# Convolution LayerNorm: chunk sums by VectorE and GpSimd, one TensorE product per statistic

### What is the reference?

```
def layernorm(x, g, b):
    mu = mean(x, axis=-1); xc = x - mu
    return xc * rsqrt(mean(xc * xc, axis=-1) + EPS) * g + b

def conv_branch(u_ext, w_dw, b_dw, g_ln, b_ln, w_out):
    c = depthwise_conv(u_ext, w_dw, width=31)      # 512 channels
    return silu(layernorm(c + b_dw, g_ln, b_ln)) @ w_out
```

### Which lines change?

VectorE adds the four chunks into `sq[:, 0]`, ahead of the bit search, and TensorE makes the three products once on that sum. ScalarE squares the centred chunks into two buffers, GpSimd adds each into the first, in three adds that stand between its own low-part subtractions, and TensorE again makes three products. ScalarE waits for GpSimd's adds before it writes the second buffer again.

```diff
--- before.py
+++ after.py
@@ -1941,6 +1941,7 @@
         acc = m.cT
         sq = m.room[:, R_C:R_C + 2 * NT].rearrange("p (s n) -> p s n", s=2)
         s_mean, s_cent = m.sem("conv_mean"), m.sem("conv_centered")
+        s_added, sq_added = m.sem("conv_chunks_added"), m.sem("conv_squares_added")
         rstd = sq[:, 0, :]
         sum_spans = [(SEQ, NS), (0, 512), (512, 512)]
         sums = [m.B[5], m.B[6], m.B[7]]
@@ -2022,8 +2023,14 @@
             pool.wait_ge(m.score_dots, NSTEPS + 1)
             nc.gpsimd.iota(within[:, :], [[1, PAGE]], base=0, channel_multiplier=0,
                            allow_small_or_imprecise_dtypes=True).then_inc(s_within, 1)
+            adds = {2: (1,), 3: (2, 3)}
             for u in range(2 * R0 + 2, NU):
                 gemm.lower(pool, u)
+                for c in adds.get(u - 2 * (R0 + RN), ()):
+                    pool.wait_ge(norm.squared, c + 1)
+                    if c > 1:
+                        pool.wait_ge(sq_added, c - 1)
+                    nc.gpsimd.tensor_tensor(sq[:, 0, :], sq[:, 0, :], sq[:, 1, :], ALU.add).then_inc(sq_added, 1)
 
         def tensor(pe):
             def memory_turned(n0):
@@ -2048,12 +2055,10 @@
                     gemm.tensor_unit(pe, 4, r, s)
             pe.wait_ge(m.rows_copied, QB + 3)
             gemm.tensor_unit(pe, 4, RN, 0)
-            pe.wait_ge(s_sample, TDEC + KC)
+            pe.wait_ge(s_added, KC - 1)
             pe.wait_ge(gemm.emptied[1], 3 * (R0 + RN) + 3)
-            for c in range(KC):
-                for n, (a, w) in enumerate(sum_spans):
-                    mm = nc.tensor.matmul(sums[n][:, 0:w], m.ones[:, :], acc[:, c, a:a + w],
-                                          start=(c == 0), stop=(c == KC - 1))
+            for n, (a, w) in enumerate(sum_spans):
+                mm = nc.tensor.matmul(sums[n][:, 0:w], m.ones[:, :], sq[:, 0, a:a + w], start=True, stop=True)
             mm.then_inc(s_mean, 1)
             for n in range(3):
                 if n == 2:
@@ -2061,7 +2066,10 @@
                 gemm.tensor_part(pe, 4, RN, 1, n)
             gemm.tensor_unit(pe, 4, RN + 1, 0)
             pe.wait_ge(gemm.emptied[1], 3 * (R0 + RN + 1) + 3)
-            norm.pe(pe)
+            pe.wait_ge(sq_added, KC - 1)
+            for n, (a, w) in enumerate(sum_spans):
+                mm = nc.tensor.matmul(sums[n][:, 0:w], m.ones[:, :], sq[:, 0, a:a + w], start=True, stop=True)
+            mm.then_inc(norm.summed, 1)
             for n in range(3):
                 if n == 2:
                     pe.wait_ge(norm.chain, 1)
@@ -2142,10 +2150,11 @@
             evac_gates(RN, 0, R0)
             gemm.round_hi(act, g[0], RN + 1, R0, 0)
             act.wait_ge(s_cent, 3 * KC)
+            act.wait_ge(s_mean, 1)
             for c in range(KC):
                 if c >= 2:
-                    act.wait_ge(norm.summed, c - 1)
-                nc.scalar.activation(sq[:, c % 2, :], acc[:, c, :], ACT.Square).then_inc(norm.squared, 1)
+                    act.wait_ge(sq_added, c - 1)
+                nc.scalar.activation(sq[:, min(c, 1), :], acc[:, c, :], ACT.Square).then_inc(norm.squared, 1)
                 if c == 1:
                     act.wait_ge(mem_inv, 1)
                     nc.scalar.activation(mem_rstd, mem_rstd, ACT.Sqrt).then_inc(mem_root, 1)
@@ -2209,6 +2218,12 @@
                                          pagesf[:, :].unsqueeze(2).to_broadcast([P, NPAGE // 2, PAGE]),
                                          within[:, :].unsqueeze(1).to_broadcast([P, NPAGE // 2, PAGE]), ALU.add))
 
+            dve.wait_ge(s_sample, TDEC + KC)
+            nc.vector.tensor_tensor(sq[:, 0, :], acc[:, 0, :], acc[:, 1, :], ALU.add).then_inc(s_added, 1)
+            for c in range(2, KC):
+                dve.wait_ge(s_added, c - 1)
+                nc.vector.tensor_tensor(sq[:, 0, :], sq[:, 0, :], acc[:, c, :], ALU.add).then_inc(s_added, 1)
+
             def center():
                 dve.wait_ge(s_mean, 1)
                 for n, (a, w) in enumerate(sum_spans):
@@ -2227,7 +2242,7 @@
                 for t in range(2):
                     nc.vector.tensor_scalar(memx[:, t, :], memx[:, t, :], mem_rstd[:, t:t + 1], None, ALU.mult
                                             ).then_inc(mem_done, 1)
-                dve.wait_ge(norm.summed, KC)
+                dve.wait_ge(norm.summed, 1)
                 for n, (a, w) in enumerate(sum_spans):
                     nc.vector.tensor_scalar(rstd[:, a:a + w], sums[n][:, 0:w], 1.0 / DC, EPS, ALU.mult, ALU.add
                                             ).then_inc(norm.chain, 1)
```

### What did one profiled run look like?

How to read it: one execution, slowest core, us unless ns; L and a number is a source line. 1 busy time by engine, 2 the same in 40 slices (tenths; PEclk the granted TensorE clock), 3 DMA queues, 4 the chain that set the end, 5 groups by cost and what they waited for, 6 DMA issues and landing times. The chain is left out here.

```text
span 2312.2 us, 36855 instructions
## 1 busy us (share of the span) xinstructions
PE 2107.2 (91%) x14543; PEld 1951.5 (84%) x14560; DVE 1555.2 (67%) x2089; ACT 665.8 (29%) x1150; POOL 966.9 (42%) x701
## 2 busy tenths in 40 slices
PE   5969999999999996657778899999999999999997
PEld 4938887889989995545455799998999999999997
DVE  6069999999969996946775445557666665554313
ACT  4153222222223213402333312343222222222102
POOL 5113432222112212777775223446766776522120
PEclk9999999999999997866899999999999999999999
DMA  5112223233223245887775545512222212353212
GB/s 178 42 53 54 63 63 82 83 117 118 93 67 133 85 133 208 285 313 251 247 227 149 160 129 150 180 72 75 63 79 84 84 58 83 133 189 107 70 37 101
DMA packets 240361, 283.15 MB, mean 122 GB/s; under 512 B 38243, under 2 KB 193936, under 8 KB 237629
## 3 DMA queue, kind: packets, MB, share of 16 engines
q1 hardware_dynamic: 192462, 158.12, 22.3%
q0 software_dynamic: 23552, 70.28, 9.6%
q10 hardware_dynamic: 24183, 52.52, 6.0%
HBM read 229.08 MB, written 52.15 MB: 122 GB/s over the span
## 5 line engine op out<-in xcount | busy, mean ns | idle before, releaser
L3046 PE MATMUL banks<-ffn_in_hi,ffn_in_w_hi 128*128 128x272 f32 x1232 | 357.9, 291 | 10.0 <-DVE ffn_b L3315 4.1
L3049 PE MATMUL banks<-ffn_in_hi,ffn_in_w_lo 128*128 128x272 f32 x1232 | 357.1, 290 | 0.0
L399 PE MATMUL banks<-h_hi,in_w_hi 128*128 128x384 f32 (+1 forms) x1056 | 351.1, 333 | 0.8 <-ACT pidx_relu_out L1867 0.8
L401 PE MATMUL banks<-h_hi,in_w_lo 128*128 128x384 f32 (+1 forms) x1056 | 344.6, 326 | 0.0
L400 PE MATMUL banks<-h_lo,in_w_hi 128*128 128x384 f32 (+1 forms) x1056 | 344.2, 326 | 0.0
L421 POOL TENSOR_TENSOR in_w_lo<-in_w_raw,in_w_hi 128x1024 fp32r<-128x1024 f32 x48 | 128.0, 2668 | 380.2 <-ACT in_w_hi L205 380.1
L421 POOL TENSOR_TENSOR ffn_w_lo<-ffn_w_raw,ffn_w_hi 128x512 fp32r<-128x512 f32 (+2 forms) x64 | 114.8, 1794 | 366.7 <-ACT ffn_w_hi L205 366.7
L3046 PEld LDWEIGHTS banks<-ffn_in_hi,ffn_in_w_hi 128*128 128x128 f32 x1232 | 234.0, 190 | 11.4 <-issue 11.4
L3049 PEld LDWEIGHTS banks<-ffn_in_hi,ffn_in_w_lo 128*128 128x128 f32 x1232 | 233.9, 190 | 0.0
L399 PEld LDWEIGHTS banks<-h_hi,in_w_hi 128*128 128x128 f32 x1056 | 198.5, 188 | 11.5 <-issue 9.9
L3048 PE MATMUL banks<-ffn_in_rest,ffn_in_w_hi 128*128 128x272 f32 x704 | 204.3, 290 | 0.0
(11 more groups left out here) (440 smaller groups left out, 4870.7 us busy)
## 6 DMA issues: line engine op xcount, KB each, us to landing
in_w_raw<-in_w_in SPq DMA_DIRECT2D x48, 512.0 KB, 3.8
ffn_in_w_raw<-in_w_ffn_in SPq DMA_DIRECT2D x44, 512.0 KB, 4.8
merge_gate<-gate_spill_dram SPq DMA_DIRECT2D x24, 544.0 KB, 3.8
f_spill_dram<-ffn_f SPq DMA_DIRECT2D x22, 544.0 KB, 3.4
ffn_f_raw<-f_spill_dram SPq DMA_DIRECT2D x22, 544.0 KB, 5.3
ffn_w_raw<-in_w_ffn_out SPq DMA_DIRECT2D x24, 384.0 KB, 3.6
gate_spill_dram<-second_out ACTq DMA_DIRECT2D x16, 544.0 KB, 2.7
room<-q_spill_dram ACTq DMA_DIRECT2D x8, 1024.0 KB, 7.2
```

The costliest lines, as they stand in the source:

```text
L399: nc.tensor.matmul(out, self.w_hi[:, s, k, :], g.hi[:, k, a:a + w], start=(k == 0), stop=False)
L401: mm = nc.tensor.matmul(out, self.w_lo[:, s, k, :], g.hi[:, k, a:a + w], start=False, stop=(k == g.kc - 1))
L3046: nc.tensor.matmul(out, w_hi, b_hi[i][:, k, cols], start=(k == 0 and i not in GOES_ON), stop=False, skip_group_check=True)
L3049: mm = nc.tensor.matmul(out, w_lo, b_hi[i][:, k, cols], start=False, stop=(k == KH - 1), skip_group_check=True)
```

### How long did it take before?

| | before |
|---|---|
| median of 3 runs | 2314.73 us (2309.51 to 2316.34) |
| profiled execution, its own time | 2313.79 us |
| its span | 2312.2 us |
| TensorE products busy | 2107.2 us, 91% |
| VectorE busy | 1555.2 us, 67% |
| ScalarE busy | 665.8 us, 29% |
| GpSimd busy | 966.9 us, 42% |
| mean granted TensorE clock | 0.955 |

### Did it help?

The kernel needs nearly the same time, 0.44% less.

The changed kernel took 2302.62 us (median of 11 runs, 2297.82 to 2308.07); the kernel before, over 11 runs of the same comparison, 2311.76 us (2309.51 to 2319.17). The ratio is 0.9956, with a 95% interval from 0.9945 to 0.9967: 10.2 us faster, between 7.6 and 12.7 us. The two medians alone differ by 9.1 us.

A forecast was written before the change was run, and what follows sets the result against it. VectorE's chain was taken to set the stage's end: 5.9 + 5.3 = 11.2 us gained, less up to 2 us lost at the centring, net about 10 us, giving 2305 us, range 2300 to 2311 us.

The forecast's parts named there:

- A quarter of the products, a quarter of the time: TensorE's mean products, 656.9 to 664.8 us, shrink to 2.0 us, saving 5.9 us there and as much at the squares.
- VectorE's three adds fit into its wait: Ahead of the centring: the new adds cost about 3.9 us and fit into VectorE's 13.31 us of idle time.
- The wait at the variance vanishes: At the variance VectorE's 5.26 us wait for products goes, as TensorE is 5.9 us earlier and its products 5.9 us shorter.
- The two halves add up to the whole: On VectorE's chain: 5.9 us from earlier centring plus 5.3 us from the variance wait make 11.2 us.
- Centring moves onto GpSimd's subtraction and loses up to 2 us: VectorE's centring meets GpSimd's low-part subtraction at 659.06 us; a like meeting took 3.25 us in place of 1.19.
- GpSimd's adds may cost TensorE 1 us: At the squares, adds of about 2.5 us each end near TensorE's arrival at 682.5 us; VectorE does not see the cost.
- The strongest way to the other side: GpSimd's adds come some 12 us late, TensorE stands still for them, and the kernel takes 2317 us.
- Nothing later gives it back: After the list, the net gain of about 10 us is kept, because the next stage begins when the list is done.

### Why was the prediction right in its direction and close in its size?

The prediction gave 2305 us, about 10 us faster; measured were 2302.62 us, against 2311.76 us before in the same comparison, and a ratio that stands for 10.2 us (7.6 to 12.7). The main cause of the outcome is that VectorE, on whose chain the end of the stage hangs, no longer stands still for TensorE's sums: the wait ahead of the variance fell from 5.26 us to none, and the one ahead of the centring ended 5.8 us sooner after TensorE's first product for the mean. Together this shortened the way from that first product to VectorE's finished list of rows, for which the next stage waits, from 226.86 to 215.53 us, by 11.33 us. That VectorE's chain is the one that counts is shown from both sides: 4.36 us of idle products added on TensorE went into its slack (its wait for the list fell from 4.67 to 0.83 us, the kernel took 2303.29 us), while four more counting passes on VectorE put the list 8.4 us later and the kernel back at 2312.28 us, where the kernel before took 2312.91 us.

Step by step:

- A quarter of the products, a quarter of the time. Right: the 24 records over 7.9 us became 6 over 2.1 us, at each of the two places; 5.8 us saved at each for 5.9 forecast.
- VectorE's three adds fit into its wait. They fit, with less room than thought, and their cost was mis-sized. They were put at 3.9 us and took 5.9 us, because the first met a low-part subtraction of GpSimd and took 3.36 us where the others took 1.29 us. Of 13.31 us of idle time 1.56 us were left. With the change made for the mean alone, adds included, the way from the first product to the list was 5.82 us shorter, all that the shorter products give, so the adds cost nothing.
- The wait at the variance vanishes. Right: with the change made for the squares alone that wait was gone and the same way 5.47 us shorter. The two halves add up to the whole, as forecast: 5.82 + 5.47 us against 11.2 forecast and 11.33 measured.
- Centring moves onto GpSimd's subtraction and loses up to 2 us. This step failed: no such loss came. They did overlap, subtraction from 657.69 to 660.09 us and centring from 657.70 us, and both kept their durations: 2.40 us, and 5.40 us as before. The collision that did come was the first add's. The two differ in what they read: an add reads two operands from SBUF, the centring reads one from PSUM and one from SBUF. That this decides it is argued from the traces; no run changed the operands alone.
- GpSimd's adds may cost TensorE 1 us. They did not: each took about 2.54 us, for some 2.5 us estimated, and the last ended at 680.14 us, 0.97 us ahead of the products. The strongest way to the other side, adds that come 12 us late, did not arise.
- Nothing later gives it back. Right within the scatter: from the list to the next stage's first gather it took 10.69 us before and 10.95 us after. Most of that delay is a load of queries (7.5 and 7.7 us) which the list releases, and not TensorE's wait, from which the prediction argued; the conclusion was the same because both hang on the list.

So the forecast took about 1.2 us of losses off 11.2 us, and they were not there: the way to the list gained 11.33 us. The ratio, with 7.6 to 12.7 us, cannot tell a gain of 10 us from one of 11.2, so that it came out at 10.2 us does not bear out the losses. The changed kernel's median came 2.4 us under the forecast, but the forecast was counted from 2314.73 us, the median of three runs before, and 11 runs gave 2311.76 us, 3.0 us less. Both are small beside the scatter of one kernel's runs, some 10 us from lowest to highest.

The Trainium skill's page "GPSIMD Engine Reference", section 1 "Specifications", says that GpSimd's interfaces to SBUF are shared with VectorE, with contention when a VectorE instruction runs in a 2-port performance mode or has two SBUF inputs. The traces agree in these two cases: the add (two SBUF inputs) went from 1.29 to 3.36 us beside the subtraction, the centring (one input in PSUM) stayed at 5.40 us. By that rule the step on the centring would not have been forecast, and the one on the adds would.

Two inputs are not the only case that is slowed. This operation of the list has a single tensor input; in the changed kernel a GpSimd subtraction is under way (805.60 to 810.21 us), in the kernel with more TensorE work the subtraction starts only at 810.01 us:

```profile
808.04 3.25 DVE L2316 TENSOR_SCALAR room<-room 128x2048 int32<-128x2048 f32 x1
```

```profile
808.41 1.23 DVE L2318 TENSOR_SCALAR room<-room 128x2048 int32<-128x2048 f32 x1
```

It took 3.25 us in the first and 1.23 us in the second, where a two-input operation of the same 128x2048 takes 2.29 us alone. It may be the other case of the rule, a 2-port mode; no trace names the mode, so this stays open.

### What carries over to other kernels?

Before an engine is relieved of work, ask who waits for that work and whether the waiter is on the chain that sets the end: here 11.6 us less on TensorE were worth 11.3 us up to the list because VectorE waited for them, and TensorE's own busy time had 4.7 us of slack. Work moved onto the waiting engine is free as long as it fits into its wait; leave room, since a 1.29 us add took 3.36 us beside GpSimd. To learn which of two engines at about full load sets the end, lengthen each in turn by a few microseconds and watch the wait between them.

### What did the runs show of the hardware that was not expected?

With TensorE kept busy its next work was faster, and in that execution the following stage began later. In the changed kernel TensorE stood idle for 4.67 us before the last transposes; the windows of that trace (columns: length, busy time of PE, PEld, DVE, ACT, POOL with counts, granted clock, DMA share, GB/s):

```profile
850.00:867.00 17.00, 16.74 (x78) 14.40 (x76) 16.73 (x9) 1.71 (x5) 0.00 (x0) 1.00 0.42 163
...
871.30:877.00 5.70, 4.85 (x22) 4.45 (x22) 1.08 (x5) 2.34 (x4) 0.00 (x0) 0.54 0.82 302
```

The granted clock was 1.00 (2.4 GHz) before the idle time and 0.54, nearly all of it at 1.2 GHz, after. In the changed kernel with 4.36 us more work on TensorE, idle for 0.83 us only, the same stretch read:

```profile
871.90:875.00 3.10, 2.69 (x22) 2.39 (x22) 1.08 (x4) 1.84 (x4) 0.00 (x0) 1.00 0.69 213
```

Eight transposes took 1.04 us there, and 1.91 us in the changed kernel:

```profile
871.89 1.91 PE L2105 MATMUL banks<-ident,mkvT 128*128 128x128 f32 x8
```

It brought nothing: the stores of what they make were issued 1.6 us earlier (875.33 for 876.91 us), and so ran beside the load of the queries for 5.2 us in place of 2.2; that load took 8.6 us, where it took 7.5 to 7.7 us in the other five kernels, and the first gather came 11.9 us after the list in place of 10.95. That the stores slowed the load is argued from the order of the issues, from one execution, and was not tested alone.

The time at which a kernel enters the stage wanders by some 6 us from execution to execution (first mean product from 651.4 to 657.8 us), while VectorE entered within 2.3 us. With TensorE at 651.4 us VectorE's idle time ahead of the centring was 8.9 us, without the adds; the adds (5.9 us) and the shorter products (5.8 us) would ask for 11.7 us of it, so by this estimate some 2.8 us of the gain for the mean would be missing. No profiled execution of a kernel with the adds showed that case, so it stays open.
